# Convolution columns projected first, token tiles loaded at once, centring on ScalarE in the first stage of a decoder trunk

## The edit

All eight token tiles get buffers of their own (in `head` and `rest`, which the projection fills later) and are loaded without waits, with the first weights behind the fifth; constants and the layer norm's gain and bias are loaded from ScalarE's queue. Centring becomes one activation on ScalarE with scale 1/std and bias -mean/std, and VectorE takes the next tile's statistics before it finishes this one. `x_hi` and `x_lo` of a tile are made two tiles later. The first halves of pair 0 are projected in four pieces, one behind each of the last four transposes. The pairs are projected in the order `ORDER`, with pair 4 (the convolution's gate) second; loops over pairs on SyncE and ScalarE are written out. The wait for the stores of the normalised input moves from the end of the stage to the first evacuation.

```diff
--- before.py
+++ after.py
@@ -78,21 +78,23 @@
 
 
 
+
+    ORDER = (0, 4, 1, 5, 6, 7, 2, 3, 8, 9, 10)
     with ExitStack() as ctx:
-        xin, xln, gb = actT[:, 0:2, :], actT[:, 2:4, :], actT[:, 4:6, :]
-        staged = xin
+        xin, xln, gb = head, rest, actT[:, 4:6, :]
+        staged = actT[:, 0:2, :]
         x_hi, x_lo = (ctx.enter_context(nc.sbuf_tensor(n, [P, KT, T], FR)) for n in ("x0_hi", "x0_lo"))
         stat = ctx.enter_context(nc.sbuf_tensor("ln_in_stat", [P, 2, 16], F32))
         w_raw = ctx.enter_context(nc.sbuf_tensor("w_raw", [P, 2, KT, P], F32))
         w_hi, w_lo = (ctx.enter_context(nc.sbuf_tensor(n, [P, 2, KT, P], FR)) for n in ("w_hi", "w_lo"))
-        x_in = [sem(f"x_in{j}") for j in range(2)]
+        x_in = [sem(f"x_in{t}") for t in range(TT)]
         w_in = [sem(f"w_in{j}") for j in range(2)]
         x0_out = [sem(f"x0_out{j}") for j in range(2)]
         gb_in, const_in = sem("gb_in"), sem("const_in")
         w_taken = sem("w_taken")
         w_rounded, w_split = sem("w_rounded"), sem("w_split")
         dve_chain = sem("b1_dve")
-        var_ready, std_ready = sem("var_ready"), sem("std_ready")
+        var_ready, std_ready, shift, centred = (sem(n) for n in ("var_ready", "std_ready", "x_shift", "x_centred"))
         normed = sem("x_normed")
         ln_done = sem("ln_done")
         turned = sem("turned")
@@ -114,23 +116,17 @@
         @block.sync
         def _(sp):
             for t in range(TT):
-                if t >= 2:
-                    sp.wait_ge(ln_done, t - 1)
-                sp.dma_start(xin[:, t % 2, :], A["x"][t]).then_inc(x_in[t % 2], 16)
-                if t == 0:
-                    sp.dma_start(M.const[:, :], A["consts"]).then_inc(const_in, 16)
-                    sp.dma_start(gb[:, :, :], A["ln_in"]).then_inc(gb_in, 16)
-                if t == 1:
+                sp.dma_start(xin[:, t, :], A["x"][t]).then_inc(x_in[t], 16)
+                if t == 4:
                     for j in range(2):
                         sp.dma_start(w_raw[:, j, :, :], A["w_t"][j].rearrange("p (k c) -> p k c", k=KT)).then_inc(w_in[j], 16)
             sp.dma_start(cw[:, :, :], A["conv_w"]).then_inc(cw_in, 16)
             sp.dma_start(mu[:, :], A["rk_mu"]).then_inc(mu_in, 16)
             sp.dma_start(vec[:, :, :], A["rk_vec"]).then_inc(vec_in, 16)
-            with sp.Fori(1, NWT // 2) as i:
+            for i in range(1, NWT // 2):
                 for j in range(2):
                     sp.wait_ge(w_split, 2 * i + (j - 1))
-                    sp.dma_start(w_raw[:, j, :, :], A["w_t"][bass.ds(2 * i + j, 1), :, :].rearrange(
-                        "o p (k c) -> p (o k) c", k=KT)).then_inc(w_in[j], 16)
+                    sp.dma_start(w_raw[:, j, :, :], A["w_t"][2 * ORDER[i] + j].rearrange("p (k c) -> p k c", k=KT)).then_inc(w_in[j], 16)
 
         @block.gpsimd
         def _(pool):
@@ -146,13 +142,9 @@
 
             pool.wait_ge(gb_in, 16)
             for t in range(TT):
-                j = t % 2
-                if t >= 2:
-                    pool.wait_ge(x0_out[j], 16 * (t // 2))
-                    pool.wait_ge(turned, t - 1)
-                add_bias(nc, pool, xin[:, j, :], xln[:, j, :], gb[:, 1, :], normed, t + 1, ln_done)
-                if t in (2, 3):
-                    rest_of_weights(0, t - 2)
+                add_bias(nc, pool, xin[:, t, :], xln[:, t, :], gb[:, 1, :], normed, t + 1, ln_done)
+                if t in (3, 4):
+                    rest_of_weights(0, t - 3)
             with pool.Fori(1, NWT // 2) as i:
                 for j in range(2):
                     pool.wait_ge(proj_done[j], i)
@@ -168,14 +160,32 @@
                 turned_x = ps[:, 4 + 2 * (t % 2):6 + 2 * (t % 2), :].rearrange("p b (k q) -> p (b k) q", q=P)
                 nc.vector.tensor_tensor(x_lo[:, :, cols], turned_x, x_hi[:, :, cols].bitcast(F32), ALU.subtract).then_inc(x_split, 1)
 
-            dve.wait_ge(gb_in, 16)
+            def measure(t):
+                st = stat[:, t % 2, :]
+                dve.wait_ge(x_in[t], 16)
+                for n in range(2):
+                    link(nc.vector.bn_stats(st[:, 6 * n:6 * n + 6], xin[:, t, n * HALF:(n + 1) * HALF]))
+                nc.vector.bn_aggr(st[:, 12:14], st[:, 0:12]).then_inc(var_ready, 1)
+
+            def shift_of(t):
+                st = stat[:, t % 2, :]
+                dve.wait_ge(std_ready, t + 1)
+                link(nc.vector.reciprocal(st[:, 15:16], st[:, 14:15]))
+                nc.vector.tensor_scalar(st[:, 12:13], st[:, 12:13], st[:, 15:16], -1.0, ALU.mult, ALU.mult).then_inc(shift, 1)
+
+            measure(0)
             for t in range(TT):
-                j = t % 2
-                dve.wait_ge(x_in[j], 16 * (t // 2) + 16)
-                normalise(nc, dve, link, xin[:, j, :], stat[:, j, :], gb[:, 0, :], var_ready, std_ready, t + 1, normed)
-                if t:
-                    rest_of_x(t - 1)
-            rest_of_x(TT - 1)
+                if t + 1 < TT:
+                    measure(t + 1)
+                shift_of(t)
+                if t >= 2:
+                    rest_of_x(t - 2)
+                if t == 0:
+                    dve.wait_ge(gb_in, 16)
+                dve.wait_ge(centred, t + 1)
+                nc.vector.tensor_tensor(xin[:, t, :], xin[:, t, :], gb[:, 0, :], ALU.mult).then_inc(normed, 1)
+            for t in range(TT - 2, TT):
+                rest_of_x(t)
 
             dve.wait_ge(ln_done, TT)
             link(nc.vector.memset(conv_in[:, :, 0:TAPS - 1], 0.0))
@@ -198,7 +208,7 @@
             for n, y, at in ((0, head[:, RW_R:RW_R + 2, :], RW_R), (2, rest[:, RW_K:RW_K + 2, :], NHEAD + RW_K),
                              (4, rest[:, RW_V:RW_V + 2, :], NHEAD + RW_V), (6, rest[:, RW_LORA:RW_LORA + 2, :], NHEAD + RW_LORA)):
                 for j in range(2):
-                    dve.wait_ge(proj_kept[j], at // 2 + 1)
+                    dve.wait_ge(proj_kept[j], ORDER.index(at // 2) + 1)
                 nc.vector.tensor_tensor(tmp[:, :, 1:T], y[:, :, 0:T - 1], y[:, :, 1:T], ALU.subtract)
                 link(nc.vector.tensor_scalar(tmp[:, :, 0:1], y[:, :, 0:1], -1.0, None, ALU.mult))
                 for c in range(2):
@@ -219,6 +229,8 @@
 
         @block.scalar
         def _(act):
+            act.dma_start(M.const[:, :], A["consts"]).then_inc(const_in, 16)
+            act.dma_start(gb[:, :, :], A["ln_in"]).then_inc(gb_in, 16)
             act.wait_ge(const_in, 16)
 
             def keep(t):
@@ -226,33 +238,47 @@
                 nc.scalar.copy(x_hi[:, :, t * P:(t + 1) * P],
                                ps[:, 4 + 2 * (t % 2):6 + 2 * (t % 2), :].rearrange("p b (k q) -> p (b k) q", q=P)
                                ).then_inc(x_rounded, 1)
-                act.dma_start(A["x_dram"][t], xln[:, t % 2, :]).then_inc(x0_out[t % 2], 16)
-
-            for t in range(TT):
+                act.dma_start(A["x_dram"][t], xln[:, t, :]).then_inc(x0_out[t % 2], 16)
+
+            def root(t):
                 act.wait_ge(var_ready, t + 1)
                 nc.scalar.activation(stat[:, t % 2, 14:15], stat[:, t % 2, 13:14], ACT.Sqrt, bias=M.ln_eps).then_inc(std_ready, 1)
-                if t >= 1:
-                    keep(t - 1)
-                if t in (1, 2):
-                    act.wait_ge(w_in[t - 1], 16)
-                    nc.scalar.copy(w_hi[:, t - 1], w_raw[:, t - 1]).then_inc(w_rounded, 1)
-            keep(TT - 1)
-
-            def evacuate(first, end, dst, at):
-
-                with act.Fori(first, end) as i:
+
+            def centre(t):
+                st = stat[:, t % 2, :]
+                act.wait_ge(shift, t + 1)
+                nc.scalar.activation(xin[:, t, :], xin[:, t, :], ACT.Identity, scale=st[:, 15:16], bias=st[:, 12:13]).then_inc(centred, 1)
+
+            root(0)
+            for t in range(TT):
+                if t >= 2:
+                    keep(t - 2)
+                if t + 1 < TT:
+                    root(t + 1)
+                centre(t)
+                if t in (2, 3):
+                    act.wait_ge(w_in[t - 2], 16)
+                    nc.scalar.copy(w_hi[:, t - 2], w_raw[:, t - 2]).then_inc(w_rounded, 1)
+            for t in range(TT - 2, TT):
+                keep(t)
+
+            def evacuate(i):
+
+                for j in range(2):
+                    n = 2 * ORDER[i] + j
+                    dst = head[:, n, :] if n < NHEAD else rest[:, n - NHEAD, :]
+                    act.wait_ge(proj_done[j], i + 1)
+                    nc.scalar.copy(dst, ps[:, 2 * j:2 * j + 2, :].rearrange("p b n -> p (b n)")).then_inc(proj_kept[j], 1)
+
+            for i in range(NPT // 2):
+                if i == 0:
                     for j in range(2):
-                        act.wait_ge(proj_done[j], i + 1)
-                        nc.scalar.copy(dst[:, bass.ds(2 * i + (j - at), 1), :],
-                                       ps[:, 2 * j:2 * j + 2, :].rearrange("p (o b) n -> p o (b n)", o=1)).then_inc(proj_kept[j], 1)
-
```

(30 more changed lines are left out.)

## The computation

```python
def layer_norm(x, g, b, eps=LN_EPS):
    xf = x.astype(jnp.float32)
    mu = xf.mean(-1, keepdims=True)
    var = jnp.square(xf - mu).mean(-1, keepdims=True)
    return ((xf - mu) * lax.rsqrt(var + eps)).astype(x.dtype) * g + b

x = layer_norm(x, ln_in_g, ln_in_b)
cols = x @ w_in[l]
(a_val, a_gate, b_cols, c_u, c_v, d_q, ...) = jnp.split(cols, in_points, axis=-1)
out_a = conv_mixer(a_val, a_gate, ...)      # 31-tap causal convolution of a_val * sigmoid(a_gate)
out_b, v_first = rwkv7_mixer(b_cols, ...)   # shifts b_cols by one token, normalises k per head
...
mix = jnp.concatenate([out_a, out_b, out_c, out_d], axis=-1) @ w_out[l]
x = layer_norm(ALPHA * x + mix, ...)        # then memory attention and a mixture of experts
```

## Where the time went without the edit

| | us |
|---|---|
| median of 3 runs | 1902.94 (1900.47 to 1906.93) |
| the profiled execution: time | 1904.13 |
| the profiled execution: span | 1902.2 |
| TensorE busy in the span | 1606.8 (84%) |
| VectorE busy | 960.6 (51%) |
| ScalarE busy | 549.5 (29%) |
| GpSimd busy | 308.6 (16%) |

### Its profile

How to read it: one execution, slowest core, us unless ns; L and a number is a source line. 1 busy time by engine, 2 the same in 40 slices (tenths; PEclk the granted TensorE clock), 3 DMA queues, 4 the chain that set the end, 5 groups by cost and what they waited for, 6 DMA issues and landing times. The chain is left out here.

```text
span 1902.2 us, 25656 instructions
## 1 busy us (share of the span) xinstructions
PE 1606.8 (84%) x10061; PEld 1213.8 (64%) x10062; DVE 960.6 (51%) x1434; ACT 549.5 (29%) x800; POOL 308.6 (16%) x239
## 2 busy tenths in 40 slices
PE   2799995778999549983995999999739999999987
PEld 2688873455665238981783765678527777777753
DVE  6202998534432775547440220145364748555857
ACT  2111001322233331112110211121134647554753
POOL 3233430420000020002225400002200000000011
PEclk9899997879999779997997999999859999999999
DMA  5211110300000000002225710112237758857885
GB/s 179 90 44 44 54 35 0 123 0 1 1 1 1 27 1 3 3 3 91 98 78 193 265 66 13 53 55 89 83 159 289 291 216 310 330 194 313 336 323 213
DMA packets 39851, 221.93 MB, mean 117 GB/s; under 512 B 6753, under 2 KB 7521, under 8 KB 31201
## 3 DMA queue, kind: packets, MB, share of 16 engines
q1 hardware_dynamic: 23216, 162.44, 22.7%
q0 software_dynamic: 9648, 33.75, 5.0%
q10 hardware_dynamic: 6912, 24.68, 3.2%
HBM read 183.10 MB, written 37.75 MB: 116 GB/s over the span
## 5 line engine op out<-in xcount | busy, mean ns | idle before, releaser
L2127 PE MATMUL ps<-ex_w_hi,ex_x_hi 128*128 128x512 f32 x352 | 140.3, 399 | 4.3 <-DVE ex_x_lo L2071 4.3
L296 PE MATMUL ps<-x_hi,w_hi 128*128 128x512 f32 x352 | 141.3, 401 | 2.4 <-DVE x_lo L169 2.4
L296 PE MATMUL ps<-x_lo,w_hi 128*128 128x512 f32 x352 | 140.2, 398 | 0.0
L2127 PE MATMUL ps<-ex_w_lo,ex_x_hi 128*128 128x512 f32 x352 | 140.1, 398 | 0.0
L296 PE MATMUL ps<-x_hi,w_lo 128*128 128x512 f32 x352 | 140.1, 398 | 0.0
L2127 PE MATMUL ps<-ex_w_hi,ex_x_lo 128*128 128x512 f32 x352 | 139.9, 398 | 0.0
L1711 PE MATMUL ps<-actT,xa_wq 128*128 128x512 f32 x256 | 110.5, 592 | 0.0
L73 POOL TENSOR_TENSOR o_y<-o_z,o_gb 128x1024 f32<-128x1024 f32 x16 | 48.3, 3022 | 371.7 <-DVE o_z L67 371.7
L192 DVE SCALAR_TENSOR_TENSOR head<-actT,conv_w,head 128x1024 f32<-128x1024 f32 x60 | 99.7, 1702 | 1.1
L1649 DVE COPY xa_qT<-ps 128x1024 f32<-128x1024 f32 x4 | 4.9, 1225 | 167.2 <-PE ps L1711 167.2
L1711 PEld LDWEIGHTS ps<-actT,xa_wq 128*128 128x128 f32 x256 | 48.6, 190 | 59.5 <-issue 59.3
(11 more groups left out here) (441 smaller groups left out, 3586.6 us busy)
## 6 DMA issues: line engine op xcount, KB each, us to landing
w_gate<-in_moe_wg SPq DMA_DIRECT2D x16, 2048.0 KB, 8.2
w_up<-in_moe_wu SPq DMA_DIRECT2D x16, 2048.0 KB, 10.9
w_down<-in_moe_wd SPq DMA_DIRECT2D x16, 2048.0 KB, 12.6
y_dram<-ex_y ACTq DMA_DIRECT2D x23, 512.0 KB, 10.9
w_raw<-in_w_t SPq DMA_DIRECT2D x22, 512.0 KB, 3.6
y_dram<-xa_zero_row POOLq DMA_DIRECT2D x17, 512.0 KB, 12.6
o_res<-x_dram SPq DMA_DIRECT2D x16, 512.0 KB, 3.3
x_dram<-o_y ACTq DMA_DIRECT2D x16, 512.0 KB, 2.9
```

Of the source, the lines that this page charges most:

```text
L296: mm = nc.tensor.matmul(ps[:, 2 * j + n, :], left[:, j, k, :], right[:, k, half], start=k == x == 0, stop=k == KT - 1 and x == 2)
L2127: mm = nc.tensor.matmul(ps[:, bank, :], left[:, k, :], right, start=k == z == 0, stop=k == KT - 1 and z == 2)
```

## Measured

New time over old: 0.9753, so faster.

| | before | after |
|---|---|---|
| median, us | 1903.1 (1900.47 to 1906.93, 4 runs) | 1856.49 (1855.14 to 1857.04, 4 runs) |
| ratio to before | | 0.9753, 95% interval 0.9735 to 0.977 |
| profiled execution: time, span | 1904.13, 1902.2 | 1856.76, 1854.8 |
| pair 0 of the projection ends | 84.2 | 63.4 |
| the convolution's product starts | 177.6 | 90.1 |

Where no wait stands ahead of the eight matmuls, their start is that of their first weight load, 0.2 to 0.3 us ahead of the first matmul.

A forecast was written before the change was run, and what follows sets the result against it. The prediction took the first stage to end behind TensorE, with slack in the front and in the wait for the convolution: 21 + 23.8 + 3.1 = 48 us saved, so 1855 us, range 1848 to 1866.

The forecast's parts named there:

- TensorE's 23.8 us wait for VectorE's chain: Before the eight matmuls of the squares' sum: with the gate pair second, TensorE's idle 23.8 us goes.
- The size of the chain: VectorE from the convolution's start to the square of the keys: 131 us as before, so from near 89 to near 220.
- The front: First stage up to the end of pair 0: ends near 63 us instead of 84.1, saving 21; the uncertain term.
- VectorE's pace of a token tile: In the front: 6.64 us a tile, 2.10 of it centring, falls to about 4.5, taken as 4.7 with a hand-off.
- The first gain: VectorE on the first token tile: ends near 10.5 us, as the tile no longer waits for the gain table.
- The eighth gain: VectorE on the last token tile: ends near 43.5 us.
- TensorE's second half tiles: Pair 0 of the projection: bias, transposes and quartered first projections last to about 52 us; the second half tiles end near 63.
- the last part of the way: From the eighth gain, near 43.5 us, through bias, transposes and quartered first projections, to about 52.
- The clock: The eight matmuls behind the wait: at full clock instead of 0.50 they take 3.1 us less than their 6.2.
- The slower case: TensorE, fed in quarters, gets half clock for some five tiles: costs 55 us, gives about 1910; slower was given 0.02.
- Nothing later changed: Behind the first stage: no change, as the next stage starts behind TensorE's last transposes.

## Review

### Why the time fell by 47 us, and where the forecast's steps held

**The main cause, 27 us.** The forecast said that with the convolution's gate columns projected second instead of fifth, TensorE's 23.8 us wait for VectorE's chain (convolution, token shift, square of the keys) goes away, and with it the half clock behind it. Shown from both sides. With the order alone put into the kernel before, the eight matmuls that sum the squares started at 283.0 us instead of 308.6, all at full clock; the next stage started 28.6 us earlier, 1.5 of which were not the order's. The kernel took 1874.29 us, 22.4 less than before on its chip, with an interval of 18 to 28. With the order alone taken out of the changed kernel, the 23.8 us wait came back, the next stage started 25.7 us later, and the kernel took 0.9903 of the time before on its chip, where the changed one takes 0.9753. The new front does not touch this wait, because the convolution and TensorE's arrival both count from the end of the first pair of column tiles (pair 0).

**The size of the chain.** The forecast took 131 us from the convolution's product to the end of the square, as in the kernel before. In the changed kernel it is 136.8 (90.1 to 226.9). The 60 taps are not the cause: they take 99.7 us in both. The 5.8 us lie behind them, nearly all in three groups of operations of the token shift and the scaling of the keys, where GpSimd splits weights at the same time:

```profile
210.66 4.70 DVE L215 SCALAR_TENSOR_TENSOR rest<-actT,rwkv_mu,rest 128x1024 f32<-128x1024 f32 x2
210.69 2.40 POOL L141 TENSOR_TENSOR w_lo<-w_raw,w_hi 128x1024 fp32r<-128x1024 f32 x1
...
220.43 4.10 DVE L222 TENSOR_SCALAR rest<-rest,rwkv_vec 128x1024 f32<-128x1024 f32 x2
```

In the kernel before VectorE's two took 2.48 and 1.42 us. There TensorE stood still from 284.8, so GpSimd, which splits the next weights when a column tile is done, had stopped too. With the old order in the changed kernel the chain took 130.9 us again, and in each kernel where TensorE streamed on beside it, 136.8 or 136.9. So 131 us was its length with TensorE standing still beside its last 24 us, and a forecast in which that wait goes should not have kept it. It did not matter with the gate second, as TensorE comes at 263.8. It did with the gate fourth: the square ended at 271.7, and the next stage started 10.9 us later than in the changed kernel.

**The front, 20.7 us where 21 were forecast: the size is in part luck.** The step that failed is the one that put the front down to VectorE's pace of a token tile, 6.64 us with 2.10 of centring, and let TensorE's pieces follow from it. In the kernel before, that pace does not bring the last tile: its gain started 12.8 us behind the one ahead of it, because ScalarE and VectorE stood behind the one piece of first half tiles on TensorE:

```profile
48.92 1.23 DVE L67 TENSOR_TENSOR actT<-actT 128x1024 f32<-128x1024 f32 x1
57.54 1.22 DVE L169 TENSOR_TENSOR x_lo<-ps,x_hi 128x1024 fp32r<-128x1024 f32 x1 [7.39 <-ACT x_hi L226]
...
61.74 1.23 DVE L67 TENSOR_TENSOR actT<-actT 128x1024 f32<-128x1024 f32 x1
```

The largest of the parts that were tried is the quartering. With the first half tiles in one piece of 12.4 us again, pair 0 ended 10.1 us later: ScalarE waited 8.99 us for transposes queued behind the piece, the last token tile went through the chain of engines alone, and TensorE idled and came back at a lower clock. The pace counts for less: with centring back on VectorE pair 0 ended 4.7 us later. The two overlap, 11.8 us together. The other 9.0 us go to the remaining parts of the change (early loads, statistics ahead, rounding later), which no run separates.

Nor is 2.10 us what centring costs. On five of the eight tiles of the kernel before it took 0.81 us, as on the first:

```profile
12.66 0.81 DVE L66 TENSOR_SCALAR actT<-actT,ln_in_stat 128x1024 f32<-128x1024 f32 x1
```

The two tiles that the forecast read were the two where GpSimd was splitting weights beside it. In the changed kernel the gain meets the split instead, and takes 2.66 us for 1.23.

Three figures came out otherwise. The first gain ended at 13.0, not 10.5: the second tile's statistics, which waited for their load until 8.4, stood ahead of it and cost 1.4 us, and the way over ScalarE 0.7 more than centring on VectorE had. The pace was 4.38 us, better than 4.7, but 5.8 for two tiles. The eighth gain ended at 45.7, not 43.5. TensorE's second half tiles began at 51.8 all the same, as forecast, because the last part of the way took 6.1 us and not the 8.5 allowed for it: two errors that cancelled.

**The clock, 2.7 us behind the wait and 2.7 in the front.** The forecast was 3.1 us for the eight matmuls. They take 3.5 us at clock 1.00 in the changed kernel against 6.2 at 0.50 before, 2.7 less; from their start to the next stage the changed kernel took 3.0 us less. The second half tiles of pair 0 took 14.3 us before, at a mean of 0.79, and 11.6 at 1.00 after, which is part of the front's 20.7. The granted clock was 0.50 behind the 23.8 us wait and 1.00 where none stood. By the Trainium skill, "TensorE: Matmul & The Clock Gate", section "What's actually happening", the engine runs at 1.2 GHz when idle or cold and at 2.4 GHz once busy. The traces agree.

**The slower case.** Half clock for some five column tiles, from feeding TensorE in quarters, did not come: only the first six matmuls of the first quarter were slow (0.54 to 0.78 us each instead of 0.39), and from 38.7 us to the end of the sum the matmuls ran at full clock. With one piece in place of the quarters the low clock came back behind it (a mean of 0.87 over the second half tiles).

**Nothing later changed**, as forecast: 47.7 us were saved by the start of the next stage, 47.4 over the span.

### What to carry to other kernels

Order independent pieces of a long TensorE stream by what hangs on them on other engines: the one that starts a long side chain goes early enough that the chain ends before the stream needs it. A little too late costs the wait and a slow clock after it. Earlier than that should be worth nothing: here the chain was done 37 us early, and by the same count the third place would do as well (90.1 + 22.3 + 136.8 = 249.2, against 263.8), an estimate that was not tried. A long run of matmuls put into a pipeline of small steps stalls every in-order engine whose next input is queued behind it; here four quarters, one to a token tile of 4.4 us, took that stall away (no other cut was tried). A chain's length measured while another engine stands still can grow once that engine runs on: here by 5.8 us of 131. When two parts of a change are undone one by one, undo them together as well before adding them up.

### What the runs showed of the hardware

The granted clock in the windows reads 1.00 from the start of the span, but the first projections say otherwise. TensorE in the timeline of the changed kernel, start us and us of one:

```profile
37.92 0.63 PE L320 MATMUL ps<-x_lo,w_hi 128*128 128x512 f32 x1
38.35 0.54 PE L320 MATMUL ps<-x_hi,w_lo 128*128 128x512 f32 x1
38.72 0.40 PE L320 MATMUL ps<-x_hi,w_hi 128*128 128x512 f32 x1
...
40.32 1.10 PE L330 MATMUL ps<-consts,rest 128*128 128x128 f32 x8
```

They come 0.43 us apart up to 38.35 and 0.23 us apart from 38.72; a token tile's eight transposes take 1.97 us before that and 1.10 after. So the clock was low through the first tiles, with TensorE busy for 8.40 of the first 35 us, and the column doesn't show it: up to the first change of clock, durations are the better witness here.

A wait of 6.9 us was enough to halve TensorE's clock: the eight matmuls behind it took 6.1 us at a granted 0.50 instead of 3.5. Behind 23.8 us of waiting in the same place they took 6.2 at 0.50 in the kernel before, and 5.0 at a mean of 0.62 with the storage order and the new front. So the loss did not grow with the wait.

VectorE's gain took 2.66 us instead of 1.23 where GpSimd was splitting weights. GpSimd's subtraction ran from 28.53 to 30.89, 2.36 us like the other one of the front; the gain was listed from 29.31 and ended at 31.97, about its own length after the other had finished. The Trainium skill, "SBUF — State Buffer", section "🔬 SBUF: two separate sides", says that a VectorE operation with two SBUF inputs and a GpSimd operation that reads SBUF exclude each other for a whole instruction. This trace agrees. VectorE's statistics, with one input, kept their 1.41 us beside GpSimd's bias. One tensor input is no safeguard in itself, though: centring on VectorE has one and took 2.10 us beside a split against 0.81 alone, and the two operations that scale the keys 4.10 against 1.42. The taps of the convolution, which have two SBUF inputs, show a spread by line, in the changed kernel and in the one before:

```profile
L202 DVE SCALAR_TENSOR_TENSOR head<-actT,conv_w,head x60: 1272/1285/3424, 94.0 to 193.4; 128x1024 f32<-128x1024 f32 x60
...
L192 DVE SCALAR_TENSOR_TENSOR head<-actT,conv_w,head x60: 1271/1285/3425, 181.5 to 280.9; 128x1024 f32<-128x1024 f32 x60
```

Their mean was 1.70 us in both, against a median of 1.285. That GpSimd's splits lengthen taps and shifts is read from which operations lie beside each other; no run left the splits out.
